# Another order for the opening of a hybrid layer kernel, with turns of the unit matrix ahead of the first tile

### Which function is being tuned?

```python
h = _f32(_rmsnorm(x, ab_norm_g[i]))
proj = h @ _f32(ab_w_in[i])
z_a, xbc, dt_raw, z_b, q, k, v, ig, fg, og = jnp.split(proj, AB_SPLITS, axis=-1)
...
y = jnp.concatenate([y_a, y_b], axis=-1) @ _f32(ab_w_out[i])
...
x = x + y.astype(x.dtype)
return _rmsnorm(x, final_norm_g)
```

### What was edited?

The 26 turns are transposes of the unit matrix into a bank that is written anew later. All eight tiles of x have a place early (six of their own); the rows of gains, taps and biases are loaded by ScalarE's queue in 5 transfers, not 11. Tile 3 is turned into banks of its own. Gains, copies and low parts go quarter by quarter in the order in which the products read them; product 0 waits for four low parts. VectorE, not GpSimd, makes the low parts of the first eight weights. The gates' weights go to another buffer. The first block's taps have another order in the table of columns (`tap`).

```diff
+WARM = 26
+
+
+GAINED = [(0, 0), (0, 1), (1, 0), (2, 0), (3, 0), (1, 1), (2, 1), (3, 1)] + [(t, s) for t in (4, 5, 6, 7) for s in (1, 0)]
+EARLY_HI = [(0, "11"), (1, "11"), (0, "12"), (2, "11"), (3, "11"), (1, "12"), (2, "12"), (3, "12")]
+EARLY_LO = [(t, a) for a in ("11", "12") for t in range(4)]
+LATE = [(u, a) for u in (0, 1) for a in ("22", "s1", "s3")] + [(u, a) for u in (2, 3) for a in ("22", "s1")]
+LATE += [(u, "s3") for u in (2, 3)] + [(u, a) for a in ("s2", "s4") for u in range(4)]
+SUMS = [(u, a) for u in (0, 1) for a in ("s1", "s3", "s2")] + [(u, a) for a in ("s1", "s3", "s2") for u in (2, 3)]
+SUMS += [(u, "s4") for u in range(4)]
...
-        XIN = 4
         x_in = [p1[:, :, :].rearrange("p a n -> p (a n)"), c_acc[0][:, :], c_acc[1][:, :],
-                b22[1][:, :, :].rearrange("p a n -> p (a n)")]
+                b22[1][:, :, :].rearrange("p a n -> p (a n)")] + [h[:, :, :].rearrange("p a n -> p (a n)") for h in h_f]
+        x_in += x_in[0:2]
...
-        t_bank = [[bank[4], bank[5]], [bank[6], bank[7]]]
+        t_bank = lambda t: (bank[2], bank[3]) if t == 3 else ((bank[4], bank[5]), (bank[6], bank[7]))[t % 2]
...
             def load_x(t):
-                if t >= XIN:
-                    sp.wait_ge(S["x_T"], 2 * (t - XIN + 1))
-                sp.dma_start(x_in[t % XIN], x[t * P:(t + 1) * P, :]).then_inc(S[f"x_landed{t % XIN}"], 16)
+                if t >= 6:
+                    sp.wait_ge(S["x_T"], 2 * (t - 5))
+                    sp.wait_ge(S["squared"], t - 5)
+                sp.dma_start(x_in[t], x[t * P:(t + 1) * P, :]).then_inc(S[f"x_landed{t}"], 16)
...
-            load_x(0)
-            load_x(1)
-            at = 0
-            for r in rows:
-                sp.dma_start(row_in[at:at + r.shape[0], :], r).then_inc(S["rows_in"], 16)
-                at += r.shape[0]
-            load_x(2)
-            load_x(3)
+            for t in range(4):
+                load_x(t)
             load_b(0, 0, 0)
...
-            sp.wait_ge(S["x_T"], 2 * 5)
-            sp.wait_ge(S["squared"], 5)
+            sp.wait_ge(S["x_T"], 2 * 3)
+            sp.wait_ge(S["squared"], 3)
...
-            for t in range(4):
+            for t in range(TILES):
                 scale_of(t)
                 diagonal(t)
-            low_weights(0)
-            low_weights(1)
-            scale_of(4)
-            diagonal(4)
-            scale_of(5)
-            diagonal(5)
-            scale_of(6)
-            scale_of(7)
-            diagonal(6)
-            low_weights(2)
-            diagonal(7)
-            for s in range(3, F0):
-                low_weights(s)
-            gp.wait_ge(S["d_low"], 28)
+            gp.wait_ge(S["d_low"], SPLIT)
             gp.memset(ones_row, 1.0).then_inc(S["zeroed"], 1)
+
+            gp.wait_ge(S["l_wlo"], F0)
             for s in range(F0, STEPS):
                 low_weights(s)
                 if s == seq(2, "1"):
...
-            square(0)
-            square(1)
-            square(2)
-            high_early(0)
-            square(3)
-            high_early(1)
+            at = 0
+            for r in rows:
+                act.dma_start(row_in[at:at + r.shape[0], :], r).then_inc(S["rows_in"], 16)
+                at += r.shape[0]
+            for t in range(4):
+                square(t)
+            high_early(0, "11")
             high_weights(0)
-            high_early(2)
+            high_early(1, "11")
+            high_early(0, "12")
+            high_early(2, "11")
+            high_early(3, "11")
+            square(4)
             high_weights(1)
-            high_early(3)
-            square(4)
+            for t in (1, 2, 3):
+                high_early(t, "12")
             square(5)
             high_weights(2)
             square(6)
+            for a in ("22", "s1", "s3"):
+                high_late(4, a)
             square(7)
-            high_late(4)
-            high_late(5)
             high_weights(3)
-            high_late(6)
+            for a in ("22", "s1", "s3"):
+                high_late(5, a)
             high_weights(4)
-            high_late(7)
+            for t in (6, 7):
+                high_late(t, "22")
+                high_late(t, "s1")
             high_weights(5)
+            high_late(6, "s3")
+            high_late(7, "s3")
+            for t in (4, 5, 6, 7):
+                high_late(t, "s2")
             keep_gates(0)
             high_weights(6)
+            for t in (4, 5, 6, 7):
+                high_late(t, "s4")
+            high_weights(7)
             keep_block0(0)
             keep_block0(1)
-            high_weights(7)
             keep_block0(2)
             for s in range(F0, F0 + SLOTS):
...
-            def gained(t):
+            def gained(t, s):
                 ts = slice(t * P, (t + 1) * P)
-                for i in (0, 1):
-                    if t < 4:
-                        s = i
-                        dst = (raw_11, raw_12)[s][:, :, ts]
-                    else:
-                        s = 1 - i
-                        dst = h_f[t % 2][:, HK * s:HK * (s + 1), :]
-                    dve.wait_ge(S["x_T"], 2 * t + s + 1)
-                    if t >= 6:
-                        dve.wait_ge(S["d_low"], 8 + 5 * (t - 5))
-                    dve.tensor_tensor(dst, b4(t_bank[t % 2][s]), last(cols[:, HK * s:HK * (s + 1)], P), ALU.mult
-                                      ).then_inc(S["d_h"], 1)
-
-            def low_early(t):
+                if t < 4:
+                    dst = (raw_11, raw_12)[s][:, :, ts]
+                else:
+                    dst = h_f[t % 2][:, HK * s:HK * (s + 1), :]
+                dve.wait_ge(S["x_T"], 2 * t + s + 1)
+                if t >= 6:
+                    dve.wait_ge(S["d_low"], lo_at(t - 2, "s3"))
+                dve.tensor_tensor(dst, b4(t_bank(t)[s]), last(cols[:, HK * s:HK * (s + 1)], P), ALU.mult).then_inc(S["d_h"], 1)
+
+            def low_early(t, a):
                 ts = slice(t * P, (t + 1) * P)
-                for i, (a, src) in enumerate((("11", raw_11), ("12", raw_12))):
-                    dve.wait_ge(S["a_hi"], 2 * t + i + 1)
-                    dve.tensor_tensor(A[a][1][:, :, ts], src[:, :, ts], A[a][0][:, :, ts].bitcast(F32), ALU.subtract
-                                      ).then_inc(S["d_low"], 1)
-
-            def sums_of_tile(t):
-                u = t - 4
-                ts = slice(u * P, (u + 1) * P)
-                h21, h22 = h_f[t % 2][:, 0:HK, :], h_f[t % 2][:, HK:KT, :]
-                if u == 0:
+                src = {"11": raw_11, "12": raw_12}[a]
+                dve.wait_ge(S["a_hi"], hi_at(t, a))
+                dve.tensor_tensor(A[a][1][:, :, ts], src[:, :, ts], A[a][0][:, :, ts].bitcast(F32), ALU.subtract
+                                  ).then_inc(S["d_low"], 1)
+
...
+            def sum_of(t, a):
+                ts = slice((t - 4) * P, (t - 3) * P)
+                h21, h22, s1, h11, h12 = h_f[t % 2][:, 0:HK, :], h_f[t % 2][:, HK:KT, :], s1_f[t % 2][:, :, :], raw_11[:, :, ts], raw_12[:, :, ts]
+                if (t, a) == (4, "s1"):
                     dve.wait_ge(S["d_low"], 8)
-                dve.wait_ge(S["d_h"], 2 * t + 2)
-                dve.tensor_tensor(s1_f[t % 2][:, :, :], h21, h22, ALU.add).then_inc(S["d_sum"], 1)
...
+            def low_weights(s):
+                dve.wait_ge(S["a_whi"], s + 1)
+                dve.tensor_tensor(w_lo[s % SLOTS][:, :, :], operand(0, split_of(0, s))[:, :, :],
+                                  w_hi[s % SLOTS][:, :, :].bitcast(F32), ALU.subtract).then_inc(S["l_wlo"], 1)
...
-            gained(0)
-            for t in range(1, 4):
-                gained(t)
-                low_early(t - 1)
-            low_early(3)
-            sum_weights(0, "D21")
-            gained(4)
-            sums_of_tile(4)
-            low_late(4)
-            gained(5)
-            sums_of_tile(5)
-            low_late(5)
+            gained(0, 0)
+            gained(0, 1)
+            gained(1, 0)
+            low_early(0, "11")
+            gained(2, 0)
+            low_weights(0)
+            gained(3, 0)
+            for t in (1, 2, 3):
+                low_early(t, "11")
+            for t in (1, 2, 3):
+                gained(t, 1)
+            low_early(0, "12")
+            low_early(1, "12")
+            low_weights(1)
+            low_early(2, "12")
+            low_early(3, "12")
+            for t in (4, 5):
+                gained(t, 1)
+                gained(t, 0)
+                for a in ("s1", "s3", "s2"):
+                    sum_of(t, a)
+                for a in ("22", "s1", "s3"):
+                    low_late(t, a)
+                if t == 4:
+                    low_weights(2)
+                    sum_weights(0, "D21")
+                else:
+                    low_weights(3)
             dve.wait_ge(S["g_landed"], 32)
             dve.tensor_tensor(g_raw[:, KT:, :], g_raw[:, HK:KT, :], g_raw[:, 0:HK, :], ALU.subtract).then_inc(S["g_diff"], 1)
```

(172 more changed lines are left out.)

### Where does the old version spend its time?

How to read it: one execution, slowest core, us unless ns; L and a number is a source line. 1 busy time by engine, 2 the same in 40 slices (tenths; PEclk the granted TensorE clock), 3 DMA queues, 4 the chain that set the end, 5 groups by cost and what they waited for, 6 DMA issues and landing times.

```text
span 1599.1 us, 23606 instructions
## 1 busy us (share of the span) xinstructions
PE 1530.5 (96%) x9088; PEld 1314.7 (82%) x9088; DVE 915.1 (57%) x1476; ACT 649.5 (41%) x1272; POOL 585.5 (37%) x333
## 2 busy tenths in 40 slices
PE   6899999999999999998999999999999999999897
PEld 5688989898999987777788877888888888887686
DVE  5756787685854449999535343346545235563633
ACT  5443533343432214434344342345555333555421
POOL 4335453535354426565665530132221113211110
PEclk8999999999999989999999999999999999999999
DMA  4124242424254255565686430012121102113612
GB/s 162 42 78 145 67 146 67 145 66 145 67 158 132 74 166 166 168 200 184 194 283 217 132 119 14 27 55 85 49 62 37 34 14 80 60 41 112 250 67 106
DMA packets 151133, 176.43 MB, mean 110 GB/s; under 512 B 9718, under 2 KB 126706, under 8 KB 150002
## 3 DMA queue, kind: packets, MB, share of 16 engines
q1 hardware_dynamic: 151026, 174.98, 33.4%
HBM read 122.46 MB, written 52.43 MB: 109 GB/s over the span
## 4 chain that ended last, share of the span: by engine, by line
PE 46%; DVE 2%; DMA 1%; issue 1%; ACT 0%; POOL 0%; SPq 0%; POOLq 0%; DVEq 0%; ACTq 0%
PE b_ps L2353 22%; PE b_ps L2398 4%; PE b_ps L2373 4%; PE b_ps L2303 3%; PE b_ps L2304 3%; PE b_ps L2305 3%; PE b_ps L2385 2%; PE b_ps L2455 2%; PE b_ps L2456 2%; PE b_ps L2457 2%; DMA b_yy<-z 1%; PE b_ps L2406 0%; PE b_ps L2321 0%; DMA z<-b_y_T 0%; DVE b_y_T L2144 0%
## 5 line engine op out<-in xcount | busy, mean ns | idle before, releaser
L1874 POOL TENSOR_TENSOR b_w<-b_w_raw,b_w 128x1024 fp32r<-128x1024 f32 x66 | 158.6, 2405 | 358.0 <-DVE b_w L2133 253.4
L2353 PE MATMUL b_ps<-a_h_hi,b_w 128*128 128x512 f32 x768 | 265.7, 406 | 2.9 <-DVE a_h_lo L2111 2.9
L381 POOL TENSOR_TENSOR b_w<-b_y_T,b_w 128x1024 fp32r<-128x1024 f32 x60 | 155.8, 2598 | 208.1 <-ACT b_w L450 208.1
L2353 PEld LDWEIGHTS b_ps<-a_h_hi,b_w 128*128 128x128 f32 x768 | 145.1, 189 | 36.9 <-issue 3.9
L2353 PE MATMUL b_ps<-a_h_lo,b_w 128*128 128x512 f32 x384 | 150.6, 392 | 0.0
L892 PE MATMUL b_ps<-b_w,p_hi 128*128 128x256 f32 x768 | 139.2, 284 | 0.0
L684 DVE SCALAR_TENSOR_TENSOR b_w_raw<-p_out_raw,p_cols,b_w_raw 128x1024 f32<-128x1024 f32 x60 | 122.1, 2041 | 13.5 <-ACT b_w_raw L481 12.0
L892 PEld LDWEIGHTS b_ps<-b_w,p_hi 128*128 128x128 f32 x768 | 120.2, 192 | 0.6
L892 PE MATMUL b_ps<-b_w,p_lo 128*128 128x256 f32 x384 | 108.8, 283 | 0.0
L2144 DVE CUSTOM_DVE_ANT_0 b_y_T<-b_ps,a_neg_dist 128x128 f32<-128x128 f32 (+5 forms) x96 | 72.1, 777 | 62.8 <-PE b_ps L2373 52.3
L450 ACT CAST b_w<-b_y_T 128x1024 fp32r<-128x1024 f32 x60 | 62.8, 1046 | 110.3 <-DVE b_y_T L645 56.7
(11 more groups left out here) (409 smaller groups left out, 3621.3 us busy)
## 6 DMA issues: line engine op xcount, KB each, us to landing
b_y_T<-in_ab_w_in SPq DMA_DIRECT2D x33, 512.0 KB, 4.3
tok<-p_out_raw SPq DMA_DIRECT2D x64, 256.0 KB, 2.4
b_w_raw<-in_ab_w_out SPq DMA_DIRECT2D x32, 512.0 KB, 3.8
b_w_raw<-in_c_w_in SPq DMA_DIRECT2D x32, 512.0 KB, 4.1
feat<-b_w_raw SPq DMA_DIRECT2D x20, 512.0 KB, 3.0
c_fe<-feat SPq DMA_DIRECT2D x7, 1280.0 KB, 6.7
yt<-b_y_T SPq DMA_DIRECT2D x8, 1024.0 KB, 10.8
b_y_raw<-yt SPq DMA_DIRECT2D x32, 256.0 KB, 4.2
```

The costliest lines, as they stand in the source:

```text
L381: gp.tensor_tensor(w_lo[s % SLOTS][:, :, :], operand(n, split_of(n, p))[:, :, :], w_hi[s % SLOTS][:, :, :].bitcast(F32), ALU.subtract).the ...
L1874: gp.tensor_tensor(w_lo[:, w, :], w_raw[u % W_RAW][:, :], w_hi[:, w, :].bitcast(F32), ALU.subtract).then_inc(S["l_wlo"], 1)
L2353: mm = pe.matmul(o, x, y, start=(k == 0 and q == 0), stop=(k == KT - 1 and q == 2))
```

### What were the times without the change?

| | before |
|---|---|
| time, median of 3 | 1601.54 us |
| profiled execution | 1600.81 us |
| its span | 1599.1 us |
| TensorE busy | 1530.5 us (96%) |
| VectorE busy | 915.1 us (57%) |
| ScalarE busy | 649.5 us (41%) |
| GpSimd busy | 585.5 us (37%) |
| TensorE busy in the first 70 us | 49.43 us |
| VectorE busy in the first 70 us | 52.11 us |

### Did it help?

Faster: a run takes 0.9% less time than it did.

| | before | after |
|---|---|---|
| time, median | 1601.54 us (5 runs, 1596.73 to 1602.62) | 1587.36 us (5 runs, 1582.52 to 1589.13) |
| ratio to before, 95% interval | | 0.991, 0.9889 to 0.993 |
| profiled execution / its span | 1600.81 / 1599.1 us | 1582.52 / 1580.6 us |
| TensorE waits in the first 75 us | 20.7 us | 3.9 us |
| product 0 starts | 25.12 us | 17.02 us |

The change is faster by 14.2 us by the medians, 11 to 18 us by the interval (0.7% and 1.11% of 1601.54). The profiled execution after is the fastest of its five, so its span, 18.5 us shorter, shows more than the median does.

What follows compares the result with a forecast made beforehand. TensorE was taken to set the pace (busy 1,530 of 1,599 us); product 4 starting near 53 instead of 69.2 us saves 16 us, nearly all reaching the end: 1,585.5 us, range 1,579 to 1,594.

Steps and rivals of the forecast that it cites:

- The step sum: Opening: product 0 near 17 us, then products, tiles and gates of about 36 us, so product 4 near 53, not 69.2.
- the slow stretch behind product 0: Opening: granted clock 0.50 after the long wait; goes with that wait and the turns, at least half of 5 us.
- The wait for tile 7: Gate product in the opening: waits another 5.16 us for tile 7; VectorE by its list still keeps ahead of TensorE.
- the forecast's condition: Before tile 0: the turns end at about 7 us and cost nothing if the norm rows have landed.
- Nearly all of it reaches the end.: Behind the opening: work unchanged and TensorE-bound, so nearly all 16 us gained should reach the end.
- two causes for the earlier product 0: Opening: GpSimd no longer splits weights beside VectorE's low parts; product 0 needs four low parts, not seven; 8 us earlier.
- the second cause: Opening: GpSimd's weight splitting, during which VectorE spent 5.53 us on two low parts that take 1.28 elsewhere, is removed.
- VectorE's extra 10 us: Opening: VectorE takes over eight weight splits, 1.28 us each, about 10 us, yet keeps ahead of TensorE.
- The way to the other side: From product 2 on: VectorE falls behind, the clock falls again, about 1,606 us; slower by over 0.5% had chance 0.03.

Runs made afterwards that it cites:

- the order alone: The changed kernel without the 26 turns of the unit matrix (WARM = 0): 1586.58 us, ratio 0.9896 to the kernel before.
- two executions of the change: Profiled executions of the changed kernel, from its first run (1587.36 us, ratio 0.991) and a repeat on another chip (1586.67 us, ratio 0.9921).

### Why was the prediction right?

**The main cause.** The opening in the order of need makes the gain: product 0 waits for the four low parts that it reads and VectorE makes those first, so it starts at 17.02 us instead of 25.12, and the tiles, products and gates behind it run without a wait (34.57 us from product 0 to product 4, 44.08 before). With the whole change but the 26 turns of the unit matrix the kernel took 1586.58 us, ratio 0.9896, as fast as the whole change (1587.36 us, 0.991), and product 4 started 14.45 us earlier than before. With the turns alone the ratio was 0.9977 and product 4 came 1.0 us earlier. With product 0 made to wait for all eight low parts the wait ahead of it grew from 1.78 to 7.12 us, the granted clock fell to 0.58 behind it, and the kernel took 1593.43 us, ratio 0.9943: about 6 us of the gain hang on that wait. Of the 8.1 us by which product 0 moved, 5.0 are the shorter wait (6.80 us before, 1.78 after). The other 3.0 are an earlier tile 3 (13.29 us for 16.26), and they took the turns and the new order together: tile 3 started at 14.87 us with the turns alone and at 16.43 with the order alone. The rest of the new order (lists, loads, banks) was not taken apart by runs.

**The size.** Forecast: 1,585.5 us; measured: 1587.36. The step sum held too. Product 0 was put near 17 us and came at 17.02; product 4 near 53 and came at 51.59 (69.20 before). Of these 17.6 us, 8.1 are the earlier product 0. The other 9.5 lie between products 0 and 4 (44.08 us before, 34.57 after): 5.16 were the wait for tile 7 ahead of the gates' product, and nearly all of the remaining 4.35 are matmuls that had run at the slow clock, 2.8 us right behind product 0's start and 1.35 in the gates' product. The forecast gave the slow stretch behind product 0 at least half of 5 us, which holds, and left out the one in the gates' product. The wait for tile 7 it counted as gone, on no other ground than that VectorE keeps ahead by its list. It did: the gates' product waits until VectorE has multiplied all eight tiles with the gain; it began tile 7 at 60.91 us before, and after it does so well ahead of TensorE, which reaches that product at 46.07:

```profile
40.58 1.28 DVE L596 TENSOR_TENSOR p_h_f<-b_ps,p_cols 128x512 f32<-128x512 f32 x2
```

That this wait is 5.19 us with the turns alone and gone with the order alone shows that the order took it away; which line of the order did is argued from the lists and not shown by a run of its own. That product 0 came at 17.02 as forecast is in part luck: the forecast's condition was that the rows of gains have landed when the turns end, and in two of the other kernels run, with the same loads, they landed at 8.61 and 8.88 us and tile 3 started 2.4 and 2.7 us later.

**"Nearly all of it reaches the end."** It does in the traces: from the start of product 4 the kernel takes 1529.9 us before, and 1529.0 and 1530.3 in two executions of the change. The medians show 14.2 us and, on another chip, 15.2, not 17.6; the first interval (11 to 18 us) holds the larger number, the second ends at 17.1. In the traces the remainder varies from 1526.5 to 1533.7 us over eight executions, and where a window's granted clock falls far behind the opening differs from one to the next (0.53 at 580 to 590 us before, 0.67 at 560 to 570 after, 0.71 at 650 to 660 with the order alone). Whether the median execution of the change loses two or three microseconds in such stretches, or in the opening where the rows land late, stays open: only one execution of each run left a trace, and both of the change are the fastest of their sets.

**The reason that was not needed.** The forecast named two causes for the earlier product 0, and one of them was that GpSimd no longer splits weights beside VectorE's low parts (5.53 us for two that take 1.28 elsewhere). The slow stretch is real. The Trainium skill, "GPSIMD Engine Reference", section Specifications, says that GpSimd shares its SBUF interfaces with VectorE, with contention where VectorE reads two inputs from SBUF; the row of 5.53 us agrees. But the new order does without the second cause: with it and GpSimd splitting the eight weights again, four low parts took 4.52 us (2.48 in the kernel before, away from the splits), yet these stand behind the ones that product 0 needs, and TensorE waited the same 1.78 us after tile 3. That kernel took 1588.01 us, ratio 0.9921, and lost 1.8 us between products 0 and 4, of which 1.49 were a wait for a diagonal that stood behind a split. So taking over the splits was a small part. What it would have given in the old order, where the slow low parts lay ahead of product 0, no run shows.

**VectorE's extra 10 us cost nothing.** Eight splits at 1.22 us are 9.8 us, and from 17.02 us on TensorE waited for nobody in the first 75 us of either trace of the change (from 17.10 us on in the second). The way to the other side, VectorE falling behind from product 2 on (about 1,606 us), did not come about.

**The turns.** The forecast put them into the slow stretch behind product 0 as well, and that was wrong: with the order alone the granted clock is 1.00 there too. What they give is tile 0 at 1.97 us instead of 3.65 to 3.75 and a part of the next tiles, 3.2 us at product 4 in the trace, and no difference that the times show (1586.58 us without them, 1587.36 with). Put into the kernel before by themselves they did show, with 3.1 us by the medians (ratio 0.9977, 0.9965 to 0.9989), though product 4 came only 1.0 us earlier in the trace. They need the small rows of gains to land in time, since TensorE turns those ahead of tile 0: with the rows 2.31 and 2.44 us behind the turns' end, tile 0 took 3.40 and 3.41 us in spite of the turns; with 0.53 and 1.64 us it took 1.97.

### What carries over to other kernels?

Where TensorE has no slack behind an opening, list for the first matmul which operands it reads, make exactly those first, and let it wait for them alone; the wait saved brings more than itself, since TensorE's granted clock was 0.50 and 0.58 behind the long waits here (6.80 and 7.12 us). A slow stretch of an engine (here VectorE beside GpSimd) need not be removed if it can be moved behind the last thing that is waited for (here at a price of 1.8 us further on). Matmuls without use ahead of the first real one are worth what the slow first matmuls cost, one to three microseconds here, and most of what they gave tile 0 was lost where TensorE paused for 2.31 or 2.44 us between the two.

### What did the runs show of the hardware?

The clock did not fall or hold by the length of a pause alone. One wait far behind the opening took 2.85 us in the kernel before and in the changed one; before, the granted clock was 0.73 from 950 to 955 us behind it, after, 1.00 from 933 to 938. The first matmul behind the wait, before and then after:

```profile
949.91 0.77 PE L2353 MATMUL b_ps<-a_h_hi,b_w 128*128 128x512 f32 x1 [2.85 <-DVE a_h_lo L2111]
```

```profile
933.19 0.47 PE L2404 MATMUL b_ps<-a_h_hi,b_w 128*128 128x512 f32 x1 [2.85 <-DVE a_h_lo L2162]
```

In the opening the pauses with a slow clock behind them were the longer ones, by a narrow margin. TensorE paused 1.64 us ahead of tile 0 in one execution of the change and tile 0 was fast; with pauses of 2.31 and 2.44 us at the same place it was slow. Ahead of product 0 a pause of 1.78 us left the granted clock at 1.00, and one of 1.81 us, with the rows turned behind tile 0, was followed by 0.78 from 15 to 20 us. In the Trainium skill, "TensorE: Matmul & The Clock Gate", section What's actually happening, the slow clock is the default state and activity releases it; tile 0 at 3.75 us without turns and 1.97 with them agrees.

In the first microseconds the granted clock of a window can't be trusted: it reads 1.00 from 5 to 10 us in the kernel before, while tile 0 (from 7.07 us) took 3.75 us and tile 3 with as many matmuls 2.05. There the duration of equal matmuls says more.
